# Two pairs of stages joined, and a hidden-value wait split in two, in a two-block transformer kernel

**Profiler page.** One profiled execution on the slowest core, in us unless ns is written; L12 is line 12 of the kernel. 1 busy time (PEld: TensorE's weight loads), 2 busy tenths in 40 slices (PEclk: granted clock), 3 DMA queues, 4 the chain that ended last, 5 costly groups with the idle time before them and its releaser, 6 DMA issues. The chain is left out here.

```text
span 3051.8 us, 56007 instructions
## 1 busy us (share of the span) xinstructions
PE 2784.8 (91%) x25293; PEld 2147.4 (70%) x25293; DVE 1119.5 (37%) x1536; ACT 921.8 (30%) x1462; POOL 789.0 (26%) x222
## 2 busy tenths in 40 slices
PE   6987988888896988989999999988999999899998
PEld 4765877777774423333689989987888778678887
DVE  3424765666346000101454556363211123321111
ACT  3123322432432100010444555553322222132222
POOL 3220431231210000000232332321444434334443
PEclk8998999999997999999999999999999999999999
DMA  7111201013041999999322221321223323223321
GB/s 260 56 32 39 70 17 61 4 60 102 4 133 42 420 427 426 427 427 426 135 79 73 80 70 56 84 83 56 91 97 98 99 72 97 83 83 97 97 97 56
DMA packets 171635, 397.69 MB, mean 130 GB/s; under 512 B 9552, under 2 KB 99637, under 8 KB 146037
## 3 DMA queue, kind: packets, MB, share of 16 engines
q1 hardware_dynamic: 170416, 390.70, 34.9%
q10 hardware_dynamic: 980, 3.40, 0.3%
HBM read 387.71 MB, written 4.19 MB: 128 GB/s over the span
## 5 line engine op out<-in xcount | busy, mean ns | idle before, releaser
L179 POOL TENSOR_TENSOR weight_ring_lo<-weight_ring,weight_hi 128x2048 fp32r<-128x2048 f32 (+1 forms) x144 | 656.5, 4559 | 1928.0 <-ACT weight_hi L168 1887.6
L168 ACT CAST weight_hi<-weight_ring 128x2048 fp32r<-128x2048 f32 (+1 forms) x144 | 271.2, 1885 | 640.3 <-PE late L226 339.7
L226 PE MATMUL late<-weight_hi,latT_hi 128*128 128x512 f32 x572 | 175.3, 429 | 0.0
L207 PE MATMUL late<-latT_hi,weight_hi 128*128 128x512 f32 x680 | 167.9, 389 | 0.0
L207 PE MATMUL late<-latT_lo,weight_hi 128*128 128x512 f32 x680 | 167.9, 389 | 0.0
L207 PE MATMUL late<-latT_hi,weight_ring_lo 128*128 128x512 f32 x680 | 167.9, 389 | 0.0
L1924 POOL TENSOR_TENSOR rws_E<-rws_AT,rw_tri 128x768 f32<-128x768 f32 x40 | 83.5, 2112 | 284.4 <-DVE rws_AT L1808 183.7
L226 PE MATMUL late<-weight_ring_lo,latT_hi 128*128 128x512 f32 x572 | 156.5, 396 | 0.0
L226 PE MATMUL late<-weight_hi,latT_lo 128*128 128x512 f32 x572 | 155.8, 394 | 0.0
L226 PE MATMUL late<-weight_hi,mlp_hid_hi 128*128 128x512 f32 x512 | 138.7, 393 | 9.8 <-issue 9.8
L3278 DVE TENSOR_TENSOR x<-x,late 128x512 f32<-128x512 f32 x64 | 44.0, 687 | 280.8 <-PE late L226 280.8
(11 more groups left out here) (630 smaller groups left out, 5339.5 us busy)
## 6 DMA issues: line engine op xcount, KB each, us to landing
weight_ring<-in_mlp_w SPq DMA_DIRECT2D x64, 1024.0 KB, 5.2
weight_ring<-in_a_wqkv SPq DMA_DIRECT2D x36, 1024.0 KB, 4.8
weight_ring<-in_w_up SPq DMA_DIRECT2D x32, 1024.0 KB, 20.2
weight_ring<-in_w_gate SPq DMA_DIRECT2D x31, 1024.0 KB, 22.2
weight_ring<-in_w_down SPq DMA_DIRECT2D x31, 1024.0 KB, 21.0
weight_ring<-in_w_mod SPq DMA_DIRECT2D x24, 1024.0 KB, 5.5
weight_hi_spare<-in_w_up SPq DMA_DIRECT2D x12, 1024.0 KB, 19.9
weight_hi_spare<-in_w_gate SPq DMA_DIRECT2D x12, 1024.0 KB, 22.2
```

Source lines behind the costliest of these rows:

```text
L168: self.nc.scalar.copy(self.view(self.hi[:, q % 2], p, True), self.view(self.slots[self.slot[p]], p, True)).then_inc(self.hi_ready, 1)
L179: self.nc.gpsimd.tensor_tensor(self.view(self.lo[:, s], p, True), self.view(self.slots[s], p, True), self.view(self.hi[:, q % 2], p, True) ...
L207: last = nc.tensor.matmul(dst, left(a, k), right(b, k), start=(a + b + k == 0), stop=(a == 1 and k == KD - 1))
L226: last = nc.tensor.matmul(dst, left(a, HK * r + k), right(b, k), start=(r + a + b + k == 0), stop=(r == 1 and a == 1 and k == HK - 1))
```

**Old kernel.**

| what | value |
|---|---|
| median of three runs | 3050.26 us |
| profiled execution | 3053.55 us, span 3051.8 us |
| TensorE matmul busy | 2784.8 us (91%) |
| VectorE / ScalarE / GpSimd busy | 37% / 30% / 26% |
| DMA | 397.69 MB, mean 130 GB/s |
| granted TensorE clock, mean | 0.971 |

**Task.**

```python
# first block, mixer (latent tokens only in the output)
u, uc = h @ w_in, hc @ w_in
ret_lat = silu(gf) * head_rms(y_f) + silu(gb) * head_rms(flip(y_b))    # retention, two directions
rw  = depthwise_conv(u[..., RET_COLS:], conv_w)                        # recurrent branch: project, 3 taps, scan
rwc = depthwise_conv(uc[..., RET_COLS:], conv_w)
lat = concat([ret_lat, rwkv_lat]) @ w_out
...
# second kind of block, layer 1: b, c, v are the three parts of y @ b_win
h = h + (b * conv3(c * v)) @ b_wout
h = h + square(relu(rms_norm(h) @ mlp_w1)) @ mlp_w2                    # FF = 4096, in four quarters
```

**Modification.** Retention is no longer a block of its own: it hands its four instruction lists to the recurrent projection, which runs them first in its block. Its PSUM tiles now lie in the places that the projection's tiles take, so TensorE waits for their release by single steps, and the loads of tables wait for the last sum of the norm. The clearing of semaphores between the two is left out. The gated convolution takes over the output projection: the panels come with the upper half of the rows first, TensorE begins with the chunks that are ready, and the norm behind it runs in the same block. In the MLPs the first two panels of a quarter wait for half of the hidden values each.

```diff
-def retention(nc, g, qT, kT, v_tok, gates, S, near, reach, latT):
+def retention(nc, g, tmp, qT, kT, v_tok, gates, S, near, reach, latT):
...
-    with ExitStack() as tmp, nc.Block() as block:
...
+    sc = [tmp.enter_context(nc.psum_tensor(f"ret_s{e}", [P, NT, P], F32)) for e in range(2)]
+    pair_sums = lambda i: tmp.enter_context(nc.psum_tensor(f"ret_y{i}", [P, 2, 2, 2, P], F32))
+    y = [pair_sums(0)]
+    ms = tmp.enter_context(nc.psum_tensor("ret_ms", [P, 2, T], F32))
+    y.append(pair_sums(1))
...
+            last = V.tensor_tensor(dst, f, b, ALU.add)
+            if hp + 1 < 4:
+                step.mark(last)
+            else:
+                last.then_inc(mixed, 1)
...
+    r = Buffers()
+    r.gpsimd, r.scalar, r.tensor, r.vector = gpsimd, scalar, tensor, vector
+    r.normed, r.logged, r.mixed = normed, logged, mixed
+    return r
-def rwkv_project(nc, g, hT, low, rkv, loads, prep_of):
+def rwkv_project(nc, g, hT, low, rkv, loads, prep_of, ret):
...
         @block.sync
         def _(sp):
+            st.load_until(sp, p0 + 3)
+            sp.wait_ge(ret.mixed, 1)
             for dst, src in loads:
                 sp.dma_start(dst, src).then_inc(tables_loaded, 16)
             st.load_until(sp, p0 + 10)
...
             def project(dst, w, c, tokens):
                 return dense(nc, dst, lambda a, k: w[a][:, k, c], lambda b, k: hT[b][:, k, tokens])
+            ret.tensor(pe)
             w = st.take_split(pe)
             project(acc[0][:], w, slice(0, P), lat)
             project(acc[1][:, 0:TC], w, slice(0, P), ctx)
+            pe.wait_ge(ret.normed, 3)
             project(acc[2][0:64, :], w, slice(P, P + 64), lat)
             project(acc[1][0:64, TC:T], w, slice(P, P + 64), ctx).then_inc(st.used, 1)
             w = st.take_split(pe)
             project(acc[3][:], w, slice(0, P), lat)
+            pe.wait_ge(ret.logged, 4)
             project(acc[4][:], w, slice(P, 2 * P), lat).then_inc(st.used, 1)
             for hp in range(4):
                 v, kv, k, r = (acc[i] for i in banks[hp])
...
                 if hp == 0:
                     pe.wait_ge(tables_loaded, 16 * len(loads))
                     pe.wait_ge(low_active, 1)
+                    pe.wait_ge(ret.normed, 4)
                     prep.decay(pe, 0)
         @block.vector
         def _(dve):
+            ret.vector(dve)
             dve.wait_ge(st.used, p0 + 1)
             conv(nc, dve, step, g, 12, low.wl, [(acc[0][:], TC, T), (acc[1][:, 0:TC], 0, TC)])
             conv(nc, dve, step, g, 13, low.al, [(acc[2][:], TC, T), (acc[1][:, TC:T], 0, TC)], 64)
...
         @block.gpsimd
         def _(pool):
+            ret.gpsimd(pool)
             st.reduce_until(pool, p0 + 8)
             prep.scale_keys(pool, 0)
             prep.scale_normed(pool, 0)
...
         @block.scalar
         def _(act):
+            ret.scalar(act)
             st.round_until(act, p0 + 4)
             act.wait_ge(step.sem, 12)
             nc.scalar.activation(low.wl[:], low.wl[:], ACT.Tanh).then_inc(low_active, 1)
...
                         else:
                             last = dense(nc, up[i % 2][h][:], left, right)
                 else:
-                    if n == 0:
-                        pe.wait_ge(hidden, NP * (q + 1))
+                    if n < 2:
+                        pe.wait_ge(hidden, NP * q + NP // 2 * (n + 1))
                     for j in range(NT):
                         u = NT * (2 * q + n // 2) + j
                         if n % 2 == 0 and u >= NT:
...
     return norm
-def gated_conv(nc, g, yT, z_hi, z_lo, banks, ahead):
+def gated_conv(nc, g, yT, z_hi, z_lo, banks, ahead, x, norm_of):
     sem, st = g.sem, g.stream
     p0 = st.taken
...
     copied = sem("gc_b_c_copied")
     rounded = sem("gc_rounded")
     step = Tally(sem("gc_steps"))
-    n_chunk = D // PW
+    lowered = sem("gc_lowered")
+    filled = sem("b_wout_filled")
+    added = sem("b_wout_first_half_added")
+    n_chunk, n_panel = D // PW, 2 * D // WIDE
+    p1 = p0 + 3 * n_chunk
     with ExitStack() as tmp, nc.Block() as block:
         bc = tmp.enter_context(nc.sbuf_tensor("gc_bc", [P, 2, 2, 2, T], F32))
         u = tmp.enter_context(nc.sbuf_tensor("gc_u", [P, 2, T], F32))
         y = tmp.enter_context(nc.sbuf_tensor("gc_y", [P, 2, T], F32))
         z = tmp.enter_context(nc.sbuf_tensor("gc_z", [P, 2, 2, T], F32))
         acc = [banks[2 * s:2 * s + 2] for s in range(3)]
+        norm = norm_of(tmp, [b[:] for b in banks])
         @block.sync
         def _(sp):
-            st.load_until(sp, p0 + 3 * n_chunk)
+            st.load_until(sp, p1 + n_panel)
         @block.tensor
         def _(pe):
...
                     else:
                         last = dense(nc, acc[part][h][:], left, right)
                 last.then_inc(st.used, 1)
+            for n in range(n_panel):
+                w = st.take_split(pe)
+                c, r = n % 2, n // 2
+                if n == 0:
+                    pe.wait_ge(copied, 2 * n_chunk)
+                if c == 0:
+                    pe.wait_ge(lowered, n_chunk // 2 * (r + 1))
+                for j in (2, 3, 0, 1) if n == 1 else range(NT):
+                    if n == 1 and j == 0:
+                        pe.wait_ge(emptied, n_chunk)
+                    last = dense_half(nc, banks[NT * c + j][:], lambda a, k: (z_hi, z_lo)[a][:, k, j * P:(j + 1) * P],
+                                      lambda b, k: w[b][:, k, :], r)
+                    if r and j + 1 < NT:
+                        last.then_inc(filled, 1)
+                last.then_inc(st.used, 1)
+            pe.wait_ge(added, 1)
+            norm.turn(pe)
         @block.gpsimd
         def _(pool):
-            st.reduce_until(pool, p0 + 3 * n_chunk + 2)
+            st.reduce_until(pool, p1 + n_panel + 1)
         @block.scalar
         def _(act):
...
                     split(c - 1)
                 st.round_until(act, p0 + 3 * c + 5)
             split(n_chunk - 1)
+            st.round_until(act, p1 + n_panel + 1)
+            for j in range(NT):
+                norm.square(act, j)
+                if j:
+                    norm.root(act, j - 1)
+            norm.root(act, NT - 1)
+            for k in range(LEAD):
+                norm.round(act, k)
         @block.vector
         def _(dve):
...
             def lower(c):
                 dve.wait_ge(rounded, c + 1)
-                V.tensor_tensor(z_lo[:, 2 * c:2 * c + 2], z[:, c % 2], z_hi[:, 2 * c:2 * c + 2].bitcast(F32), ALU.subtract)
+                V.tensor_tensor(z_lo[:, 2 * c:2 * c + 2], z[:, c % 2], z_hi[:, 2 * c:2 * c + 2].bitcast(F32), ALU.subtract).then_inc(lowered, 1)
             for c in range(n_chunk):
                 if c:
...
                 last.then_inc(emptied, 1)
                 dve.wait_ge(emptied, c + 1)
             lower(n_chunk - 1)
+            for c in range(2):
+                for j in range(NT):
+                    if j + 1 < NT:
+                        dve.wait_ge(filled, (NT - 1) * c + j + 1)
+                    else:
+                        dve.wait_ge(st.used, p1 + 3 + c)
+                    d = x[:, j, c * WIDE:(c + 1) * WIDE]
+                    last = V.tensor_tensor(d, d, banks[NT * c + j][:], ALU.add)
+                    if c:
+                        last.then_inc(norm.x_ready, 1)
+                        if j:
+                            norm.scale(dve, j - 1)
+                if c == 0:
+                    last.then_inc(added, 1)
+            norm.scale(dve, NT - 1)
+            for k in range(LEAD):
+                norm.lower(dve, k)
+    return norm
 def program(nc, a, out):
...
             st.add((w[:, r0 + hp * P:r0 + (hp + 1) * P], 0), (w[:, r0 + 512 + hp * P:r0 + 512 + (hp + 1) * P], P), n_slot=3)
         st.add_matrix(a["w_mod"], 0, 2 * D, 6 * D - D // 2, split=False, n_slot=2)
         st.add_matrix(a["w_mod"], 0, 6 * D - D // 2, 6 * D, split=False)
-        for r in range(0, D, D // 2):
-            for c in range(0, D, WIDE):
-                st.add((a["w_out"][r:r + D // 2, c:c + WIDE], 0), row=WIDE)
+        def add_rows_first(w):
+            for r in range(0, D, D // 2):
+                for c in range(0, D, WIDE):
+                    st.add((w[r:r + D // 2, c:c + WIDE], 0), row=WIDE)
+
+        add_rows_first(a["w_out"])
         st.add_slots([None] * 4, [lasting(f"slot{s}_full") for s in range(SLOTS, SLOTS + 4)])
         def add_gate_up(e):
...
         for c in range(0, D, PW):
             for part in range(3):
                 st.add((a["b_win"][:, part * D + c:part * D + c + PW], 0))
-        st.add_wide(a["b_wout"], 0, 0, D)
+        add_rows_first(a["b_wout"])
         add_mlp(1)
         with ExitStack() as first:
...
                                              [(rope[:], a["c_rope"]), (hop[:], a["c_ret_hop"]), (fade[:], a["c_ret_fade"]),
                                               (near, a["c_ret_near"]), (reach, a["c_ret_reach"])])
```

(135 more changed lines are left out.)

**After the run.** The kernel now needs 1.4% less time.

The changed kernel took 3010.71 us (median of 4 runs, 3000.55 to 3013.16) beside 3050.94 us for the kernel before (median of 4): 40.2 us less, a ratio of 0.9863 with a 95% interval of 0.9843 to 0.9883. In a second set it took 3008.55 us (4 runs) beside 3049.57 us (7 runs): 41.0 us less, 0.9869 (0.9852 to 0.9885). The profiled execution took 3009.1 us, its span 3007.0 us; TensorE's matmuls are busy for 2777.3 us (92%), granted clock 0.976.

The account below looks back on a forecast made before the run. The prediction took TensorE, 91% busy, to bound the kernel where the change acts, with its idle time to be saved. It summed 8.3 + 13.9 + 9.8 + 1 = 33 us of savings to 3017 us, range 3011 to 3026.

Parts of the forecast that it names:

- The waits, 32 us in the forecast: TensorE's stops ahead of the recurrent projection, the convolution's output projection and in both MLPs: 8.3 + 13.9 + 9.8 us saved.
- 8.3 us ahead of the recurrent projection: Retention to projection: without the barrier the first panel follows the last head sums while VectorE finishes the norm; all 8.3 us back.
- 13.9 us ahead of the convolution's output projection: Convolution: the output projection's first half runs on early chunks while VectorE finishes the last chunk; 13.9 us go.
- 9.8 us in the two MLPs: Last quarter of each MLP: starting with half the hidden values hides each 4.9 us stop under a panel; 9.8 us go.
- The slow restart, 1 us in the forecast: Behind the convolution's stop: the first group took 2.05 us where a later one took 1.07; about 1 us saved.
- a panel split a little late: Likeliest loss, no size given: a panel whose split comes a little late.
- the small tables that the scan needs: Other likeliest loss, no size given: tables now queue behind the third projection panel's use.
- The strongest way to the slower side: Projection after retention keeps the low clock (0.76 against 0.97): its 135 us grow by about 37 us, time 3055 us.

**Why the prediction was wrong.**

It forecast 3017 us, 33 us less, and at the fast end 3011; the kernel took 3010.71 us, 40.2 us less, and 41.0 us less in a second set. The direction held, and so did the mechanism, TensorE's stops going away; the sum was too small, because the slow matmuls behind the stops were priced at 1 us and were worth 4.85 us net.

**Main cause of the gain: TensorE no longer stands still at four places, and no longer runs slowly behind them.** Where the change acts the profiled execution is 37.6 us shorter: 10.0 us between retention and the scan, 27.6 us in the MLPs and the convolution. Kernels with one part alone gained, in the stretches that the part touches, 10.0 us (retention merge; 13.0 by the medians of the whole time), 13.2 us (half waits in the MLPs; 16.4) and 14.1 us (convolution merge; 16.8): 37.3 us together, so the parts add up.

**The waits, 32 us in the forecast: right.** It took three rows of TensorE's waits as saved whole, 8.3 us ahead of the recurrent projection, 13.9 us ahead of the convolution's output projection and 9.8 us in the two MLPs, and all three rows are gone. Between retention and projection 8.9 us went and not 8.3, as 0.6 us lay outside that row. Ahead of the projection it is the wait that counts: with TensorE made to wait for retention's last sum again, in one block and without the barrier, 9.4 of the 10.0 us were lost, and the kernel took 3020.69 us beside 3008.55.

**The slow restart, 1 us in the forecast for one group behind the convolution: the step that failed.** The forecast saw that the first group of four matmuls behind that stop took 2.05 us where a later one took 1.07, and counted this once. But three groups were slow there (2.05, 1.91 and 1.23 us), and slow matmuls stood behind all four stops: 1.2 us behind retention, 1.9 us behind the convolution, 1.7 us in each MLP, 6.5 us in all. In the kernel before, the granted clock was 0.58 of full speed in the 4.6 us behind the convolution's stop, so most of the time at the lower of its two levels (1.2 GHz), and 1.00 (2.4 GHz) in the 40.8 us behind that. Stretches of the kernel before: the stop, the first groups behind it, the rest (busy us of PE, PEld, DVE, ACT and POOL, then granted clock, DMA share, GB/s):

```profile
2626.10:2640.00 13.90, 0.03 (x1) 0.00 (x0) 12.24 (x11) 2.94 (x2) 4.52 (x1) 0.65 0.25 75
2640.00:2644.60 4.60, 4.56 (x12) 3.70 (x13) 0.00 (x0) 0.00 (x0) 0.00 (x0) 0.58 0.00 0
2644.60:2685.40 40.80, 40.80 (x181) 33.75 (x181) 5.79 (x10) 9.55 (x11) 13.81 (x3) 1.00 0.25 78
```

For the MLPs the trace of the kernel before with 21 extra matmuls in each stop shows that idleness is the cause: the groups behind the stop took 1.21 and 1.09 us instead of 1.97 and 1.88, with the wait still there. The page "TensorE: Matmul & The Clock Gate" of the Trainium skill describes, in the section "HAM oscillation — how this bites in real kernels", a kernel whose TensorE falls to the low clock in every wait for a transfer, and so pays for the change of clock after each wait and not once. The four stops of this trace, which wait for other engines, agree with it, at 1.2 to 1.9 us each.

**A loss that the forecast did not have: 1.65 us in the norm's transposes.** Behind the merged convolution 20 transposes took 4.05 us, before 2.40 us; 3.84 to 4.07 us in four traces with the merge, 2.40 us in four without. The half waits gave nothing back in this way: behind the first MLP the same 20 transposes took 2.40 us with and without its stop. So why they slow down behind the convolution stays open. The restart terms are thus worth 6.5 - 1.65 = 4.85 us. With 8.9 + 13.9 + 9.8 + 4.85 = 37.5 us the forecast would have been about 3013 us, inside its range.

**What is left, about 3 us (40.2 or 41.0 for 37.5), is not assigned.** It is less than the measured gain is known to: 35.7 to 47.9 us in the first set, 35.1 to 45.1 us in the second. The recurrent scan, for which the forecast had no term, may hold part of it. Its instructions are unchanged, but it took 458.7 to 464.6 us in five traces in which the projection starts late and 455.4 to 456.6 us in three in which it starts early. Stretches of low granted clock fall in different places of it (0.74 and 0.83 in two neighbouring stretches before, 1.00 and 0.86 at their place after). The same page of the Trainium skill, "TensorE: Matmul & The Clock Gate", says in its Part 1, "The HAM clock gate (the "warmup" mystery)", that the number of slow matmuls at a kernel's start differs between its runs. Here the scan, far from the start, differs between two kernels that leave it untouched: it took 464.6 us at a mean granted clock of 0.97 with the extra matmuls alone, and 458.7 us at 0.98 with the merged convolution alone. It took 458.7 us at 0.97 with the half waits alone, too, so the clock is not all of it. Whether the early start also shortens the scan stays open, since the medians of the kernels with only the half waits or only the merged convolution, where the projection starts late, also gain about 3 us more than the stretches that they touch.

**The losses that were named did not come.** The forecast feared a panel split a little late, and the small tables that the scan needs, which now queue behind the third projection panel. The list of TensorE's waits has no row for either: the tables are issued from 300.7 us on instead of 271.8, and TensorE first reads one at 313.6 us. The strongest way to the slower side, that the projection inherits retention's low clock and the time is 3055 us, is refuted: behind retention's 0.77 the first 12.4 us had 1.00 and the next 135 us 0.97, as in the kernel before.

**What to carry to other kernels.**

Price a stop of a nearly full TensorE as its idle time and the slow matmuls behind it, read from the durations of the first groups against later ones, at every stop and not at one. Then look at the next pause: a slow stretch may turn up there (1.65 us of the 1.9 behind the convolution came back so, and nothing behind the first MLP). Where a long stretch of small matmuls with many short waits lies on the path, expect its length to vary from execution to execution (5.9 us here between two kernels that leave it untouched), and compare kernels by the stretches that the change touches beside the medians.

**What the runs showed of the hardware that was not expected.**

The slow transposes. With the convolution's stop gone, the transposes of the norm, which stand behind a pause of 2.3 us in both kernels, fell to a granted clock of 0.82 over their stretch, where it was 1.00 before. The stretch of them in the changed kernel (busy us of PE, PEld, DVE, ACT and POOL, then granted clock, DMA share, GB/s):

```profile
2645.00:2654.40 9.40, 6.28 (x35) 5.03 (x33) 4.66 (x9) 2.99 (x8) 0.00 (x0) 0.82 0.36 112
```

and in the kernel before:

```profile
2685.40:2693.00 7.60, 4.37 (x33) 3.36 (x31) 4.52 (x9) 2.92 (x7) 0.00 (x0) 1.00 0.45 138
```

The same happened in the first MLP when its stop was filled with matmuls: the last 24 transposes took 4.69 us, where before they were done 3.26 us after the first of them began. The same pause can thus cost the clock or not. Whether TensorE had stood still some 50 us earlier does not decide it alone: with the half waits the first MLP's stop is gone as well, and in all four traces with them the 20 transposes behind it took 2.40 us, as before. What decides it was not tried.
